# The gated recurrence of a transformer block in four phases per head, with Tanh and Silu, and all expert-weight casts issued beside it

**Profile.** The page is one execution under the profiler, slowest core; times in us unless marked ns, Lnnn a source line. Parts: engine busy times, 40 slices in busy tenths (PEclk is TensorE's granted clock), DMA queues, the critical chain, the costliest instruction groups (busy, mean ns, idle before and its releaser), DMA issues.

```text
span 2901.1 us, 49580 instructions; the slowest of 8 cores (2827.5 to 2901.1 us)
## 1 busy us (share of the span) xinstructions
PE 1942.1 (67%) x17376; PEld 1410.4 (49%) x17376; DVE 1280.0 (44%) x3168; ACT 1034.7 (36%) x2132; POOL 1000.2 (34%) x1155
## 2 busy tenths in 40 slices
PE   7977746764564675776666656478389999999000
PEld 7974323443443333533444434333177887888000
DVE  0013546355445554255734444554433433433656
ACT  0025445555653233555645455223111111111222
POOL 0000634143333143064413432214334444443454
PEclk9999888876785787888878767567678887888555
DMA  5556775732120455666743320224354655352898
GB/s 151 152 141 187 122 132 130 103 59 44 23 48 2 165 168 153 197 124 149 148 66 63 59 52 1 80 88 167 136 230 172 222 199 187 132 198 72 265 331 308
DMA packets 109444, 393.73 MB, mean 136 GB/s; under 512 B 25485, under 2 KB 38029, under 8 KB 98064
## 3 DMA queue, kind: packets, MB, share of 16 engines
q0 software_dynamic: 44208, 188.10, 26.7%
q1 hardware_dynamic: 64992, 202.47, 22.1%
HBM read 575.19 MB, written 147.52 MB: 249 GB/s over the span
## 4 chain that ended last, share of the span: by engine, by line
PE 50%; DMA 14%; DVE 13%; ACT 11%; issue 7%; POOL 5%; SPq 1%; DVEq 0%; POOLq 0%; ACTq 0%
PE ps L400 6%; PE ps L1654 6%; PE ps L1669 5%; PE ps L1660 5%; PE ps L869 5%; PE ps L1319 5%; DMA yf<-y_pairs 4%; DMA bias<-biasg 4%; DVE Bx L964 3%; PE ps L1334 2%; POOL dm L988 2%; PE ps L880 2%; PE ps L591 2%; PE ps L602 2%; DMA wx<-wexp_bf,widx 2%
## 5 line engine op out<-in xcount | busy, mean ns | idle before, releaser
L1680 ACT ACTIVATE sa<-ps 128x512 f32<-128x512 f32 x81 | 48.4, 597 | 461.4 <-PE ps L1654 461.4
L869 PE MATMUL ps<-hT,hgw 128*128 128x512 bf16 x768 | 200.5, 414 | 4.3 <-ACT mixT L733 1.9
L988 POOL TENSOR_TENSOR dm<-Bx 128x512 f32<-128x512 f32 x64 | 73.9, 1155 | 367.1 <-DVE Bx L964 367.1
L1654 PEld LDWEIGHTS ps<-hTb,wx 128*128 128x128 bf16 x2592 | 179.9, 109 | 35.0 <-issue 34.8
L1654 PE MATMUL ps<-hTb,wx 128*128 128x128 bf16 x2592 | 187.5, 241 | 9.1 <-DMA wx<-wexp_bf,widx 7.1
L1660 PE MATMUL ps<-hTb,wx 128*128 128x128 bf16 x2592 | 183.6, 238 | 0.0
L1669 PE MATMUL ps<-wx,uT 128*128 128x512 bf16 x648 | 183.4, 435 | 0.0
L705 ACT ACTIVATE Pt<-S 128x384 bf16<-128x384 f32 (+1 forms) x256 | 138.6, 581 | 116.6 <-DVE S L816 115.6
L1716 DVE TENSOR_TENSOR uT<-sa,ps 128x256 bf16<-128x256 f32 x162 | 68.1, 421 | 251.7 <-PE ps L1660 243.9
L400 PE MATMUL ps<-scT,wst 128*128 128x3 f32 x768 | 164.0, 353 | 18.5 <-DMA wst<-w_mod 18.5
L591 PE MATMUL ps<-hT,wqk 128*128 128x512 bf16 x512 | 147.7, 427 | 41.5 <-DVE rec L829 34.0
(11 more groups left out here) (254 smaller groups left out, 4137.1 us busy)
## 6 DMA issues: line engine op xcount, KB each, us to landing
wexp_bf<-w_exp POOLq DMA_DIRECT2D x16, 3072.0 KB, 25.6
yf<-y_pairs SPq DMA_DIRECT2D x32, 1024.0 KB, 13.6
wst<-w_mod SPq DMA_DIRECT2D x12, 2048.0 KB, 10.6
bias<-biasg SPq DMA_DIRECT2D x16, 1152.0 KB, 11.0
xst<-x SPq DMA_DIRECT2D x32, 512.0 KB, 5.0
xin<-x SPq DMA_DIRECT2D x32, 512.0 KB, 5.5
x_mixed<-x SPq DMA_DIRECT2D x32, 512.0 KB, 3.3
xf<-x_mixed SPq DMA_DIRECT2D x32, 512.0 KB, 10.5
```

What stands on the lines that cost most here:

```text
L869: o = pe.e.matmul(pb, w[:, k, :], hT[:, k, t512(i)], start=k == 0, stop=k == 7)
L1654: o = pe.e.matmul(bank(t % 2)[:, fc * 128:(fc + 1) * 128], w[:, k * 512 + fc * 128:k * 512 + (fc + 1) * 128], h[:, k, :], start=k == 0, st ...
```

**Starting point.**

| | us |
|---|---|
| median of 3 runs | 2890.0 (2875.6 to 2913.4) |
| profiled execution | 2902.7 |
| its span on core 0, the slowest | 2901.1 |
| spans of the 8 cores | 2827.5 to 2901.1 |
| busy on core 0: PE, DVE, ACT, POOL | 1942.1, 1280.0, 1034.7, 1000.2 |

**Task.**

```python
def _hg_forget(f_pre, lb):
    f = lb + (1.0 - lb) * jax.nn.sigmoid(f_pre)
    return _hg_heads(1.0 - f), _hg_heads(jnp.log(f))        # k, log f
...
# per chunk: b = cumsum(log f)
#   o = (q exp(b)) S + sum over s<=t of q k exp(b_t - b_s) v
#   S = exp(b_end) S + (k exp(b_end - b))^T v
o_f, _ = _hg_scan(lq, lkf, li, lgf, s_f)
o_b, _ = _hg_scan(_flip(lq), _flip(lkb), _flip(li), _flip(lgb), s_b)
hg_out = rms(o_f + _flip(o_b)) * gain * silu(g)
```

**Patch.** The recurrence's order is rewritten; the projections, gates and chain compute the same values.

- Functions. sigmoid(-x) is written as (1 + tanh(-x/2))/2: f, b and c are evicted with Tanh (`th`, `cth`) in place of Sigmoid. The constants `noml`, `ones` of the Ln become `nhalf`, `omh`, and the factor (1 - lb)/2 of k goes into the bias of the Exp as its logarithm (`lnh`).
- Phases. Iteration g has four phases of four slots. Slots 0 to 3: f, q and c of head g (nine groups), and the reverse states of head g - 1. Slots 4 to 7: the four forward gates, with v and w. Slots 8 to 11: b and g (eight groups), and the forward states of head g itself. Slots 12 to 15: the four reverse gates, with no projection. In a gate phase the first two Lns go ahead of the first Exps. The outputs of head g - 1 are spread over slots 4, 5, 10 and 12, last quarter first.
- Chain. The states of a direction are a run of 15 instead of 16 alternating pairs; `kT` is copied in halves of 128x512, `Tb` becomes `Tf` (two buffers) and `Tr`, `At` gets four buffers. The squares of a quarter are one Square of 128x512 on ScalarE and one `reduce_sum` on VectorE, in place of four Squares with accumulators.
- Banks. Projections go through three banks; chunk products use bank 3 alone, transposes bank 7.
- Exp order. EXk comes first, and the second Exp overwrites `dm` in place, after a wait for the first.
- Casts. None in the attention; two per head in the recurrence, in slots 6 and 13. The `hgw` reloads move to slots 6, 9, 11 and 13.

```diff
@@ na_pool @@
-                    if s == 8:
-                        cast(pool, 8 * b + j)
@@ tables @@
-        PROJ = [("q", i) for i in range(4)] + [("g", i) for i in range(4)] + [("f", i) for i in range(4)] + [("c", 0)] + [("b", i) for i in range(4)] + [("v", i) for i in range(4)] + [("w", 0)]
-        PER_SLOT = [2, 2, 2, 2, 2, 1, 2, 1, 1, 1, 1, 1, 1, 1, 1, 1]
+        PROJ = [("f", 0), ("q", 0), ("f", 1), ("q", 1), ("f", 2), ("q", 2), ("f", 3), ("q", 3), ("c", 0),
+                ("v", 0), ("v", 1), ("w", 0), ("v", 2), ("v", 3),
+                ("b", 0), ("b", 1), ("b", 2), ("b", 3), ("g", 0), ("g", 1), ("g", 2), ("g", 3)]
+        PER_SLOT = [3, 2, 2, 2, 1, 2, 1, 1, 2, 2, 2, 2, 0, 0, 0, 0]
-        GATES = {9: [(0, 0), ("c", 0)], 10: [(0, 1)], 11: [(0, 2), (0, 3)], 12: [(1, 0), ("c", 1)], 13: [(1, 1)], 14: [(1, 2)], 15: [(1, 3)]}
+        RELOAD = {6: [0, 2], 9: [1], 11: [3], 13: [4]}
+        OUT_BANK = [3, 4, 3, 4]
@@ hg_keep @@
-                o = act.e.activation(sn[dr][:, t512(i)], pb, AF.Sigmoid, scale=-1.0)
+                o = act.e.activation(th[dr][:, t512(i)], pb, AF.Tanh, scale=-0.5)
@@ gate_exp @@
+            act.e.activation(EXk[n % 2][:], dm[n % 2][:], AF.Exp, bias=lnh[:, lcol:lcol + 1], scale=-sgn).then_inc(*done(ACT, "exk", b, g, dr, tb))
+            act.wait_ge(*when(ACT, "exk", b, g, dr, tb))
+            act.e.activation(dm[n % 2][:], dm[n % 2][:], AF.Exp, scale=sgn).then_inc(*done(ACT, "exq", b, g, dr, tb))
@@ hg_pe @@
+                    for n in gs[0:1]:
+                        hg_proj(pe, b, g, n)
+                    if g and s < 4:
+                        k_turn(pe, b, h, 1, s)
+                    if g < 4 and 8 <= s < 12:
+                        k_turn(pe, b, g, 0, s - 8)
+                    for n in gs[1:2]:
+                        hg_proj(pe, b, g, n)
+                    if g and s < 4:
+                        u_state(pe, b, h, 1, s)
+                    if g < 4 and 8 <= s < 12:
+                        u_state(pe, b, g, 0, s - 8)
+                    for n in gs[2:]:
+                        hg_proj(pe, b, g, n)
+                    if g < 4 and s in (6, 13):
+                        c_turn(pe, b, g, 0 if s == 6 else 1)
+                    if g < 4 and s in (7, 14):
+                        s_first(pe, b, g, 0 if s == 7 else 1)
+                    if g:
+                        for x in {2: (7, 6), 3: (5, 4), 8: (3, 2), 9: (1, 0)}.get(s, ()):
+                            at_pe(pe, b, h, x)
+                        for x in {4: (7, 6), 5: (5, 4), 10: (3, 2), 12: (1, 0)}.get(s, ()):
+                            out_pe(pe, b, h, x)
+                        if s in (8, 9, 14, 15):
+                            o_turn(pe, b, h, {8: 3, 9: 2, 14: 1, 15: 0}[s])
...
@@ hg_act @@
+                    if s == 0 and g >= 2:
+                        mix_keep(act, b, g - 2, 0)
+                    if g and s in (9, 10):
+                        mix_keep(act, b, h, 3 if s == 9 else 2)
+                    if g < 4 and s in (4, 12):
+                        gate_phase_act(act, b, g, s // 8, 0)
+                    if g < 4 and s in (5, 6, 13, 14):
+                        gate_phase_act(act, b, g, s // 8, s % 8 - 4)
+                    for n in gs[0:1]:
+                        hg_keep(act, b, g, n)
+                    if g and s < 4:
+                        k_keep(act, b, h, 1, s)
+                    if g < 4 and 8 <= s < 12:
+                        k_keep(act, b, g, 0, s - 8)
+                    if g < 4 and s in (7, 14):
+                        c_keep(act, b, g, 0 if s == 7 else 1)
+                    for n in gs[1:]:
+                        hg_keep(act, b, g, n)
+                    if g and s in (5, 6, 11, 13):
+                        square(act, b, h, {5: 3, 6: 2, 11: 1, 13: 0}[s])
+                    if g and s in (6, 7, 12, 14):
+                        o_rstd(act, b, h, {6: 3, 7: 2, 12: 1, 14: 0}[s])
+                    if g and s == 15:
+                        mix_keep(act, b, h, 1)
+                    if g < 4 and s in (7, 15):
+                        gate_phase_act(act, b, g, s // 8, 3)
+            mix_keep(act, b, 3, 0)
+        def gate_phase_act(act, b, g, dr, k):
+            if k == 0:
+                gate_ln(act, b, g, dr, 0)
+                gate_ln(act, b, g, dr, 1)
+                ctx_ln(act, b, g, dr)
+            elif k < 3:
+                gate_exp(act, b, g, dr, k - 1)
+                gate_ln(act, b, g, dr, k + 1)
+                if k == 1:
+                    ctx_exp(act, b, g, dr)
+            else:
+                gate_exp(act, b, g, dr, 2)
+                gate_exp(act, b, g, dr, 3)
+                gin_exp(act, b, g, dr)
@@ hg_dve @@
+                    if g and s < 4:
+                        if s == 0:
+                            s_keep(dve, b, h, 1)
+                        states(dve, b, h, 1, s)
+                    if g < 4 and 8 <= s < 12:
+                        if s == 8:
+                            s_keep(dve, b, g, 0)
+                        states(dve, b, g, 0, s - 8)
+                    if g:
+                        for x in {2: (7, 6), 3: (5, 4), 8: (3, 2), 9: (1, 0)}.get(s, ()):
+                            at_keep(dve, b, h, x)
+                        if s in (6, 11):
+                            o_sum(dve, b, h, 3 if s == 6 else 1)
+                        if s == 7:
+                            o_norm(dve, b, h, 3)
+                            o_sum(dve, b, h, 2)
+                    if g < 4 and (4 <= s < 8 or s >= 12):
+                        gate_phase_dve(dve, b, g, s // 8, s % 8 - 4)
+                    if g:
+                        if s == 7:
+                            o_norm(dve, b, h, 2)
+                        if s == 12:
+                            o_norm(dve, b, h, 1)
+                        if s == 13:
+                            o_sum(dve, b, h, 0)
+                        if s == 14:
+                            o_norm(dve, b, h, 0)
...
+        def square(act, b, h, qq):
+            act.wait_ge(*when(PE, "out", b, h, 2 * qq))
+            p = out_before(h, qq, 1)
+            if p:
+                act.wait_ge(*when(DVE, "hsum", b, *p))
+            act.e.activation(hsqb[:], bank(OUT_BANK[qq]), AF.Square).then_inc(*done(ACT, "hsq", b, h, qq))
+        def o_sum(dve, b, h, qq):
+            dve.wait_ge(*when(ACT, "hsq", b, h, qq))
+            p = out_before(h, qq, 2)
+            if p:
+                dve.wait_ge(*when(DVE, "ohn", b, *p))
+            dve.e.reduce_sum(hss[qq % 2][:], hsqb[:].rearrange("p (t c) -> p t c", c=128), AX.X).then_inc(*done(DVE, "hsum", b, h, qq))
@@ hg_pool @@
-                    cast(pool, 8 * b + 4 + g)
+                    if g and s < 4:
+                        carried(pool, b, h, 1, s)
+                    if g < 4 and 8 <= s < 12:
+                        carried(pool, b, g, 0, s - 8)
+                    if g < 4 and (4 <= s < 8 or s >= 12):
+                        gate_mid(pool, b, g, s // 8, s % 4)
+                    if g < 3:
+                        for w in RELOAD.get(s, ()):
+                            hgw_load(pool, b, g + 1, w)
+                    if g < 4 and s in (6, 13):
+                        cast(pool, 8 * b + 2 * g + (s == 13))
```

More of the change, by code:

```diff
@@ L275, in program @@
         dm = [A.take("dm%d" % i, [128, 512], F32) for i in range(2)]
-        EXq = [A.take("EXq%d" % i, [128, 512], F32) for i in range(2)]
         EXk = [A.take("EXk%d" % i, [128, 512], F32) for i in range(2)]
@@ new lines, in hg_pool, with carried @@
+            V.here(POOL, "end", ("hg", b))
+        def carried(pool, b, h, dr, qi):
+            for i in range(4 * qi, 4 * qi + 4):
+                c = chunk(dr, i)
+                pool.wait_ge(*when(ACT, "gin", b, h, dr))
+                pool.wait_ge(*(when(DVE, "ws", b, h, dr, i - 1) if i else when(DVE, "s0", b, h, dr)))
+                if dr and h:
+                    pool.wait_ge(*when(PE, "out", b, h - 1, 0))
+                if not dr and h >= 2:
+                    pool.wait_ge(*when(PE, "out", b, h - 2, 0))
+                dst = Tr[:, c, :] if dr else Tf[h % 2][:, c, :]
+                pool.e.tensor_scalar(dst, Ws[dr][i % 4][:], gin[h % 2][dr][:, c:c + 1], None, ALU.mult).then_inc(*done(POOL, "tb", b, h, dr, i))
```

443 lines of the change are left out of this document (203 added, 240 removed).

**Outcome.** Faster: a run takes 5.1% less time than it did.

The changed kernel takes 2731.75 us (median of 4 runs, 2716.2 to 2758.6). Its ratio to the kernel before, run beside it, is 0.949, 95% interval 0.937 to 0.962. Of 2890 us that is 138 to 147 us gained. I had forecast 2695 us, a gain of 195, with a range of 2640 to 2785. Executions in which one die ran slower than the other at a lower clock are left out of the ratios; the profile of e1 is such a one, so only its attention and recurrence stages are used.

The account below looks back on a forecast made before the run. The order of work, no engine's load, bounds the recurrence. 2901.1 less 51 (bias waits) and 150 (recurrence) gives 2700 us of span, 2702 with what surrounds it, set at 2695 for the profiled run's excess; range 2640 to 2785.

Parts of the forecast that it names:

- The casts leave the attention: Attention: four of eight casts per sequence move to the recurrence, and all five VectorE bias waits go; 51 us gained.
- The moved casts at nothing: Recurrence: the casts moved there were costed at nothing; if the cover went, late hgw would cost 25 us a head.
- phase C: Recurrence slots 8 to 11, tanh and silu for b and g with the forward states; forecast 16.7 us a head.
- The recurrence in four phases: Recurrence: a head takes 72.8 us against 95.4, the sequences 330 and 335 us; gain 150 us.
- A: Recurrence slots 0 to 3, tanh and silu for f, q, c and the previous head's reverse states; forecast 17.5 us.
- Table loads: Recurrence, ScalarE: 16 loads a sequence instead of 32, if Tanh and Silu need no load between them.
- the rival: Recurrence: Tanh and Silu do not share a table, costing 34 us in all, at most 92; time 2730; chance 18%.
- The gates overlap: Recurrence gates: two always in flight, eight taking 38.6 us against 52.9; the rival without overlap gave 2783 us, chance 13%.
- B: Recurrence slots 4 to 7, the forward gates; forecast 20.4 us for heads 1 to 3, over 24 us would be wrong.
- D: Recurrence slots 12 to 15, the reverse gates; forecast 18.2 us, over 24 us would be wrong.
- TensorE doesn't stay at half clock: Recurrence: a rival had TensorE staying at half clock after idle gate phases; 2979 us at 4%, half-way near 2835 at 4%.
- The base: Whole kernel: the profiled run was 12.7 us above the median of 2890, half put down to core 0's bias waits.

Follow-up runs that it names:

- e1: The kernel before with only the casts moved, none in the attention and two per head in its old recurrence; ratio 0.989 to the kernel before.
- e6: The changed kernel with one cast per head at slot 6 and the other four of a sequence back in the attention; 2734.64 us.
- e3: The changed kernel with no cast in the first sequence's recurrence and all sixteen, four per head, in the second's; 2867.65 us.
- e5: The changed kernel with its two casts per head at slots 4 and 12 instead of 6 and 13; ratio 0.938 to the kernel before.
- e2: The changed kernel with four casts of a sequence back in the attention and one per head at slot 0; ratio 0.959 to the kernel before.
- e4: The changed kernel with Sigmoid in place of Tanh in the evictions of f, b and c; ratio 0.954 to the kernel before.
- e9: The changed kernel as it is, timed again in five rounds on one chip; ratio 0.952 to the kernel before, median 2732.3 us.

**Why the prediction came out as it did.**

**The casts leave the attention: right in kind, too large.** I took 51 us, the most that the slowest core's profile allowed, less 7. The mean core gained 29.2 + 11.2 = 40.4 us in the profiles; putting four casts back (e6) costs 21.9 + 13.4 = 35.3; e1 as a whole gained 32 us. Core 0 of the profiled execution was no typical core: it waited 52.8 us for the bias, core 1 only 32.2.

**The moved casts at nothing: this step failed.** I asked whether the queue had room (it has) and whether an `hgw` reload could come too late (only at four casts a head, e3). I didn't ask what else comes by DMA, the instructions. It costs 14.9 us in the first sequence and 4.2 in the second (343.8 and 335.2 against 328.9 and 331.0 in e5), and it is what makes phase C 23 us instead of 18.

**The recurrence in four phases: the sum of 330 and 335 us was right where no packet is late** (328.9 and 331.0 in e5; 328.9 in e3; 330.4 and 329.4 in e2), 150.6 us less than before, where I had 150. Its parts were less so. In e5, core 0: 70 us for head 0 (64 forecast), 74.6 for each of heads 1 to 3 (72.8), 34 for the tail (31). Phase C was short by 1.5 us and A by 1.2: the scan, `reduce_sum` and a few waits between TensorE and ScalarE. The allowance of 5%, 17 us, took in these 14.5. From the last `ke` of head 0 to that of head 3, forecast at 228 us, it is 223 us in e5 and 233 in the changed kernel.

**Table loads: right.** 16 per sequence, none between Tanh and Silu; the missing loads at L901 and L905 show that the two need no switch between them here. The Trainium skill (ScalarE: Activation LUTs, Table sets) lists Tanh with Exp and with Sigmoid; no run here tests that, since Tanh stands beside neither without a load between. The loads that e4 adds show that from Silu to Sigmoid and back a switch is needed. e4 gives what Tanh was worth, 23 to 31 us, where the rival had 34 us for the same 72 loads. On the price of a switch: each load is again 1283 ns, and in 12 of the 16 of the first recurrence on core 3 the next instruction starts 1.31 us after the one ahead of the load has ended. The Trainium skill (ScalarE: Activation LUTs, What ACT_TABLE_LOAD costs) adds 1.38 us of drain to each; the trace doesn't agree, since those 1.31 us leave no room for it.

**The other rivals.** The gates overlap: B is 20.2 and D 17.9 us, under the 24 I had named as the limit and under 26. TensorE doesn't stay at half clock: the granted clock is 1.00 in a C without a gap (head 3) and 1.00 in A of head 2 (646.7 to 664.8 us); only its first group, issued at the end of D, takes 3.04 us. It falls after a gap, to 0.64, a small form of that rival which I had looked for only at the start of a phase. No later stage starts earlier and runs longer: the experts take 582 us on the mean core in both.

**The base.** By stages the gain is 176 us on the mean core of two profiled executions, by the runs that the ratio of e9 uses 151.5 us on the mean core and 139.5 on the slowest. The profiled execution of before lay higher above its usual than I took it to: mean core 2858.7 us, against 2828 to 2835 over the runs that the ratios of three later comparisons use. So of the 55 us that 195 is above 139.5, I put some 15 to 19 down to the late packets, some 8 to the attention (44 against 35 to 36), 12 to a wider spread between the cores (slowest less mean: 30.7 before, 42.7 after), and the rest, 16 to 20 us, to this base. This last part is what is left over, and no run shows it by itself. Which stage held it I can't tell, since no other execution of the kernel before has a trace.

**What to carry to other kernels.**

When bulk transfers move beside dense TensorE work, look for "issue" gaps in the middle of matmul groups, and count them: a gap costs its length and a stretch at a lower clock behind it. Issue the transfer so early in a quiet stretch that it has landed before the dense group's instructions are due; here slot 4 instead of 6 was enough. Ahead of a forecast, check what the profiled execution's mean core is worth against other runs, and size a wait that differs from core to core by the mean, not by the worst core.

**What was unexpected in the hardware.**

Instructions come by DMA beside the kernel's own traffic: packets of 16 KB on queue 8, and gaps of 1.0 to 6.2 us when they are late, 3 to 5 a core in the first recurrence, where the kernel before had 2 on eight cores together. (A second queue of that kind, q14, moves packets of 8 KB.)

The expert stage has two speeds. In the executions of the new order the cores of one die take 532 to 577 us and those of the other 579 to 649, at nearly the same clock; only in e4 two cores of the faster die are slow as well. Groups of the expert stage of the changed kernel, core 3 (622 us) and core 5 (556 us):

```profile
L1771 PE MATMUL ps<-hTb,wx 128*128 128x128 bf16 x2592 | 174.4, 220 | 41.9 <-issue 40.8
...
L1791 ACT ACTIVATE sa<-ps 128x512 f32<-128x512 f32 x81 | 48.4, 598 | 487.3 <-PE ps L1771 251.9 <-remote 142.0 <-PE ps L1765 93.4
```

```profile
L1771 PE MATMUL ps<-hTb,wx 128*128 128x128 bf16 x2592 | 161.0, 221 | 0.0
...
L1791 ACT ACTIVATE sa<-ps 128x512 f32<-128x512 f32 x81 | 48.4, 597 | 420.1 <-PE ps L1765 420.0
```

Core 3 has 40.8 us of "issue" gaps in L1771, core 5 none. But in e9, where the other die was the slow one (585 to 600 us against 539 to 562), these gaps are at most 2.0 us on every core. So they aren't the main cause; it stays open. The spread is as old as the kernel before, though not by die there: two cores of die 0 take 543 and 560 us, the other six 588 to 599. It may be much of why the slowest core stands 27 to 52 us above the mean in the runs that the ratios use.
